# Seven products for eleven more weight chunks, three weight slots before the experts, and the crowded experts' branch behind pair 12

**Profiler page.** How to read it: one execution, slowest core, us unless ns; L and a number is a source line. 1 busy time by engine, 2 the same in 40 slices (tenths; PEclk the granted TensorE clock), 3 DMA queues, 4 the chain that set the end, 5 groups by cost and what they waited for, 6 DMA issues and landing times.

```text
span 3072.2 us, 42452 instructions
## 1 busy us (share of the span) xinstructions
PE 2936.0 (96%) x17806; PEld 2221.8 (72%) x17806; DVE 1233.8 (40%) x2405; ACT 591.0 (19%) x1195; POOL 13.0 (0%) x22
## 2 busy tenths in 40 slices
PE   8999999999999899999898999999999999989999
PEld 5788889768543343343333699986899999967999
DVE  2131455322211111111111475656566666643665
ACT  2110320131211111111111210143210110242210
POOL 0000000000000000000000000000000000000000
PEclk9999999999999999999999999999999999999999
DMA  7333444423699999999999744542344444523341
GB/s 299 124 123 137 169 160 176 148 87 137 279 432 431 431 433 432 430 433 432 432 431 430 305 165 165 206 151 78 114 165 165 174 175 174 209 107 110 137 165 69
DMA packets 39016, 723.69 MB, mean 236 GB/s; under 512 B 4220, under 2 KB 4348, under 8 KB 7504
## 3 DMA queue, kind: packets, MB, share of 16 engines
q1 hardware_dynamic: 35280, 705.73, 57.2%
q0 software_dynamic: 3584, 15.74, 1.5%
HBM read 720.32 MB, written 1.12 MB: 235 GB/s over the span
## 4 chain that ended last, share of the span: by engine, by line
PE 84%; DMA 11%; ACT 2%; DVE 1%; issue 1%; SPq 0%; POOL 0%; ACTq 0%; DVEq 0%
PE ps L568 65%; DMA sb_weights<-stream 11%; PE ps L1416 9%; PE ps L1438 4%; PE ps L1394 2%; PE ps L1358 2%; PE ps L858 1%; DVE sb_x L2346 0%; PE ps L1384 0%; ACT sb_weights L1602 0%; ACT sb_k L1957 0%; DVE sb_h L2102 0%; ACT sb_weights L1683 0%; PE ps L1451 0%; ACT sb_squares L1683 0%
## 5 line engine op out<-in xcount | busy, mean ns | idle before, releaser
L568 PE MATMUL ps<-sb_h,sb_weights 128*128 128x256 f32 (+1 forms) x4240 | 760.2, 336 | 20.4 <-DMA sb_weights<-stream 8.4
L568 PEld LDWEIGHTS ps<-sb_h,sb_weights 128*128 128x128 f32 x4240 | 669.9, 192 | 92.4 <-DVE sb_h L2102 12.9
L1416 PE MATMUL ps<-sb_weights,sb_k 128*64 128x512 f32 x1536 | 340.2, 595 | 15.9 <-DMA sb_weights<-stream 10.1
L2693 DVE TENSOR_TENSOR sb_v<-ps,sb_small 128x256 f32<-128x256 f32 x128 | 48.5, 419 | 671.2 <-PE ps L1384 671.1
L1416 PEld LDWEIGHTS ps<-sb_weights,sb_k 128*64 128x64 f32 x1536 | 106.5, 137 | 218.9 <-issue 200.3
L568 PE MATMUL ps<-sb_a,sb_weights 128*128 128x128 f32 (+1 forms) x1512 | 205.5, 293 | 1.1 <-DVE sb_a L2512 1.1
L1438 PE MATMUL ps<-sb_weights,sb_k 128*64 128x512 f32 x768 | 178.5, 619 | 28.9 <-DMA sb_weights<-stream 28.5
L568 PEld LDWEIGHTS ps<-sb_a,sb_weights 128*128 128x128 f32 x1512 | 192.8, 192 | 8.3 <-issue 1.5
L568 PE MATMUL ps<-sb_v,sb_weights 128*128 128x128 f32 x1600 | 188.5, 275 | 0.0
L568 PEld LDWEIGHTS ps<-sb_v,sb_weights 128*128 128x128 f32 x1600 | 183.5, 192 | 0.0
L568 PE MATMUL ps<-sb_weights 128*128 128x256 f32 x768 | 169.3, 380 | 8.0 <-ACT sb_weights L1602 6.5
(11 more groups left out here) (346 smaller groups left out, 3272.2 us busy)
## 6 DMA issues: line engine op xcount, KB each, us to landing
sb_weights<-stream SPq DMA_DIRECT2D x72, 4096.0 KB, 27.2
sb_weights<-stream SPq DMA_DIRECT2D x142, 2048.0 KB, 7.7
sb_a<-stream SPq DMA_DIRECT2D x24, 4096.0 KB, 27.2
sb_a<-tables POOLq DMA_DIRECT2D x2, 2048.0 KB, 16.9
sb_a<-tables POOLq DMA_DIRECT2D x2, 1536.0 KB, 14.1
sb_weights<-stream SPq DMA_DIRECT2D x2, 1024.0 KB, 8.0
sb_a<-tables POOLq DMA_DIRECT2D x2, 1024.0 KB, 10.1
sb_h<-mem POOLq DMA_DIRECT2D x2, 1024.0 KB, 5.1
```

The source lines that it names most:

```text
L568: ins = pe.matmul(out, lhsT, rhs, start=start, stop=stop, skip_group_check=skip)
L1416: ins = pe.matmul(ps[own[e], :], XG[:, k * PAIR + e * LOT:k * PAIR + (e + 1) * LOT], w[e](k * 512, 512), start=k == 0, stop=k == KT - 1)
L2693: ins = dve.tensor_tensor(by_lot(z, s), by_lot(PS[TURNED[c][0]][:, :], s), bias.unsqueeze(3).broadcast_to([P, 2, 2, LOT]), ALU.add)
```

**Starting point.**

| | before |
|---|---|
| time, median of 3 runs | 3075.27 us (3073.43 to 3080.67) |
| the profiled execution's own time | 3073.98 us |
| its span in the profile | 3072.2 us |
| TensorE busy | 2936.0 us (96%) |
| VectorE busy | 1233.8 us (40%) |
| ScalarE busy | 591.0 us (19%) |
| HBM read | 720.32 MB, 235 GB/s over the span |
| chain that ended last | PE 84%, DMA 11%, ACT 2%, DVE 1%, issue 1% |

**Task.**

```python
# block 1
proj = h @ w_in                                 # qa, ka, va, ra, a_lr, qb, kb, vb, gates
log_a = log_sigmoid(a_lr @ w_lr_up + b_forget) / 16
oa = gla_chunked(qa, ka, va, log_a)             # normed, then times silu(ra)
ob = moba_attention(qb, kb, vb, rel_bias)
x = x + (g_a * (oa @ w_branch_gla) + g_b * (ob @ w_branch_moba)) @ w_out
# block 2
q, k, v, u = split(h @ w_in_2)                  # stick-breaking attention of q, k, v; pooling of u
x = x + ...
for each of 32 experts e, for the tokens that chose it:
    y += gate * ((up + 1) * glu(h @ w1[e]) @ w2[e])
```

**Patch.** Eleven chunks of blocks 1 and 2 (`ka`, two of `va`, `qb`, `kb`, `vb`, two of `ra`; `u2`, `k2`, `v2`) go from `fm` and `tm` to `project_seven`, and the other engines' programs are put in order around them. Before the experts the stream uses three slots; the other two hold the sums. The chunk `u2` comes ahead of `k2` and `v2` in the stream, and homes 1 and 2 of the experts change places. TensorE gives a home back at the first transpose or spread behind its chunk. The crowded experts' branch stands behind pair 12, between two loops.

```diff
+PRE_SLOTS = 3
+PAIRS = E // 2
+PAIRS_FIRST = 12
-    out += [columns(f("w_in_2")[0]), ...
+    out += [columns(f("w_in_2")[0])[[0, 3, 1, 2]], ...
-        HOMES = [A[:, :], WEIGHTS[:, 0:2 * CH], WEIGHTS[:, 2 * CH:4 * CH], WEIGHTS[:, 4 * CH:6 * CH]]
+        HOMES = [A[:, :], WEIGHTS[:, 2 * CH:4 * CH], WEIGHTS[:, 0:2 * CH], WEIGHTS[:, 4 * CH:6 * CH]]
-        late_order = list(range(SLOTS))
+        late_order = [2, 3, 0, 1, 4]
+        PROJECTED = {"b1": [("ka", 0), ("va", 0), ("va", 1), ("qb", 0), ("kb", 0), ("vb", 0), ("ra", 0), ("ra", 1)],
+                     "b2": [("u2", 0), ("k2", 0), ("v2", 0)]}
+        spare = [W[PRE_SLOTS][:, i * 1024:(i + 1) * 1024] for i in range(4)]
...
 TensorE, block 1
-            fm("ka", h, 1, between={0: forget_gates})
-            tm("va", h, 2, between={0: bias_tables, 1: forget_sums})
+            project_seven("b1", 0, forget_gates)
+            project_seven("b1", 1)
+            forget_sums()
+            bias_tables()
+            project_seven("b1", 2)
             keys_and_scores()
-            fm("qb", h, 1, between={0: state_sums})
-            fm("kb", h, 1, between={0: gla_values})
-            tm("vb", h, 1)
+            project_seven("b1", 3)
+            state_sums()
+            project_seven("b1", 4)
+            gla_values()
+            project_seven("b1", 5)
             for g in range(4):
                 banks.wait_emptied(pe, ("gla_o", g))
-            fm("ra", h, 2, between={1: lambda: sums("n_gla")})
+            project_seven("b1", 6)
+            sums("n_gla")
+            project_seven("b1", 7)
...
 TensorE, block 2
-            fm("k2", h, 1, between={1: lambda: first_sums("n_mix2")})
-            tm("v2", h, 1)
-            fm("u2", h, 1)
+            first_sums("n_mix2")
+            for i in range(3):
+                project_seven("b2", i)
...
 TensorE, a pair of experts
-                            if k == 0 and e == 0 and c:
-                                release(ins)
                     if c:
-                        turn(c - 1)
+                        release(turn(c - 1))
                     else:
-                        spread()
+                        release(spread())
-                                if k == 4 * c and n == 0 and e == 0:
+                                if k == 4 * c and n == 0 and e == 0 and c:
                                     release(ins)
...
-            with pe.Fori(0, LAST_PAIR // 2) as d:
+            with pe.Fori(0, PAIRS_FIRST // 2) as d:
                 pair(d, 0, first_lots)
                 pair(d, 1, first_lots)
-            pair(LAST_PAIR // 2, 0, first_lots)
-            results_copied(first_lots, LAST_PAIR)
+            results_copied(first_lots, PAIRS_FIRST)
             pe.wait_ge(sem("counted"), 1)
             with pe.If(pe.value_load(NUMS[0:1, 0:1]) > LOT):
...
-            pair(LAST_PAIR // 2, 1, first_lots)
+            with pe.Fori(PAIRS_FIRST // 2, PAIRS // 2) as d:
+                pair(d, 0, first_lots)
+                pair(d, 1, first_lots)
...
 VectorE, block 1 (the part from the scores on)
-            scale_units("qb", Q[:, 4 * T:], [0], 0.125)
+            project_combine("b1", 4)
+            project_out("b1", 3)
             for c in range(3):
                 for u in range(2):
                     b = banks.wait_filled(dve, ("kv", c, u))
...
-            scale_units("qb", Q[:, 4 * T:], [1], 0.125)
-            scale_units("kb", K[:, 4 * T:], range(2))
-            scale_units("ra", R, range(2))
+            for i in range(4, 7):
+                project_combine("b1", i + 1)
+                project_out("b1", i)
             norm_out("n_gla")
-            scale_units("ra", R, range(2, 4))
+            project_out("b1", 7)
...
 the loader, first two pairs
                 if n == 0:
+                    units_scaled(sp, "k2", 2)
+                    banks.wait_emptied(sp, ("v2", "common", 0))
                     x_added(sp, "w_out2")
                 elif n < 3:
-                    sp.wait_ge(released, (MOE_FIRST - 2, MOE_FIRST)[n - 1])
+                    sp.wait_ge(released, (MOE_FIRST - 1, MOE_FIRST)[n - 1])
```

More of the change, by code:

```diff
@@ L166, in stream_of @@
     out += [up_pairs(f("w_up")[0][:, :FF], f("w_up")[0][:, FF:]), rows_22(f("w_down")[0])]
-    out += [columns(f("w_in_2")[0]), columns(f("w_mem_kv_2")[0]), rows(f("w_out_2")[0])[::-1],
+    out += [columns(f("w_in_2")[0])[[0, 3, 1, 2]], columns(f("w_mem_kv_2")[0]), rows(f("w_out_2")[0])[::-1],
             columns(f("w_mem_q_2")[0]), rows(f("w_mem_o_2")[0])]
@@ L488, in build @@
         PAIR_CHUNKS = [(s, c) for c in range(MOE_CHUNKS) for s in range(2)]
-        late_order = list(range(SLOTS))
+        late_order = [2, 3, 0, 1, 4]
+        loads_early = [sum(1 for c in range(MOE_FIRST) if c % PRE_SLOTS == s) if s < PRE_SLOTS else 0 for s in range(SLOTS)]
         PAIR_FILLS = [4, 3, 3, 3]
@@ new lines, in build @@
+        BY_TOKEN = {"va": lambda t: V[:, t * 1536:t * 1536 + 1024], "vb": lambda t: V[:, t * 1536 + 1024:(t + 1) * 1536],
+                    "v2": lambda t: V[:, 2048 + t * 512:2560 + t * 512]}
+        BY_FEATURE = {"ka": (K, None), "qb": (Q[:, 4 * T:], 0.125), "kb": (K[:, 4 * T:], None), "ra": (R, None),
+                      "u2": (R, None), "k2": (R[:, 4 * T:], None)}
+        for l in ("l0", "l1"):
+            PROJECTED[l] = [(f"{l}_q", 1), (f"{l}_k", 0), (f"{l}_k", 1), (f"{l}_v", 0), (f"{l}_v", 1)]
+            BY_TOKEN[f"{l}_v"] = lambda t: V[:, t * 1024:(t + 1) * 1024]
+            BY_FEATURE[f"{l}_q"], BY_FEATURE[f"{l}_k"] = (Q, None), (K, None)
@@ new lines, in build @@
+        four = [O[:, 0:1024], O[:, 1024:2048], V[:, 2048:3072], EX[:, :]]
+        spare = [W[PRE_SLOTS][:, i * 1024:(i + 1) * 1024] for i in range(4)]
+        FOUR_SPARE = {"b1": spare, "b2": spare, "l0": four, "l1": four}
+        SUMS_AT = {"b1": W[PRE_SLOTS + 1][:, 0:2048], "b2": W[PRE_SLOTS + 1][:, 0:2048], "l0": A[:, 6144:8192], "l1": R[:, 0:2048]}
+        kept_early = [W[PRE_SLOTS + 1][:, 2048 + i * T:2048 + (i + 1) * T] for i in range(4)]
+        kept_late = [TR[:, i * T:(i + 1) * T] for i in range(4)]
@@ new lines, in build, with units_scaled @@
+        PROJECT_KEPT = {"b1": kept_early, "b2": kept_early, "l0": kept_late, "l1": kept_late}
+        BY_LOG = ("n_pool", "n_sb", "l0_nq", "l0_nk", "l1_nq", "l1_nk")
+        SCALED_BEFORE, n_scaled = {}, 0
+        for l in ("b1", "b2", "l0", "l1"):
+            for name, c in PROJECTED[l]:
+                if name in BY_FEATURE:
+                    SCALED_BEFORE.setdefault(name, n_scaled)
+                    n_scaled += 2
+        def units_scaled(eng, name, n):
+            eng.wait_ge(sem("units_scaled"), SCALED_BEFORE[name] + n)
@@ L546, in build, with project_buffers @@
+        def project_buffers(l, i):
+            return [FOUR_SPARE[l][(3 * i + j) % 4] for j in range(3)]
         BY_SEVEN = FT // 2
@@ L1195, in state_sums @@
                     banks.wait_emptied(pe, ("kend", t))
-                for u in range(4):
-                    banks.wait_emptied(pe, ("va", u))
+                for c in range(2):
+                    banks.wait_emptied(pe, ("va", "common", c))
                 for c in range(3):
@@ L1261, in _ @@
             fm("q2", h, 1, norm="n_mix2", between={0: lambda: late_sums("n_mix2")})
-            fm("k2", h, 1, between={1: lambda: first_sums("n_mix2")})
-            tm("v2", h, 1)
-            fm("u2", h, 1)
+            first_sums("n_mix2")
+            for i in range(3):
+                project_seven("b2", i)
             for u in range(2):
-                for n in ("q2", "k2", "v2"):
-                    banks.wait_emptied(pe, (n, u))
+                banks.wait_emptied(pe, ("q2", u))
+            units_scaled(pe, "k2", 2)
+            banks.wait_emptied(pe, ("v2", "common", 0))
             for i in range(8 + 2):
@@ L1841, in _ @@
             late_root("n_mix")
+            project_kept("b1", 0)
+            logs_and_exps()
             for t in range(2):
@@ L1849, in _ @@
             act.wait_ge(sem("small_loaded"), 16)
[L1850 to L1854, removed]
+            project_kept("b1", 1)
             for u in range(2):
@@ L1858, in _, with first_gates @@
                 act.activation(GLA["EN"][:, u * 512:(u + 1) * 512], PS[b][:, :], ACT.Exp, scale=-1 / 16).then_inc(banks.emptied[b], 1)
-            copies_v("va", 2, 1536, rounds=[(1, 0), (1, 1)], late=True)
+            for i, n in enumerate((MIX_HEADS, T5_HEADS, BAND_HEADS)):
+                copy(f"tab{i}", EX[0:n, 0:512] if i == 0 else (EX[0:n, 512:1024] if i == 1 else TR[0:n, 0:512]),
+                     lambda b, n=n: PS[b][0:n, :])
+            project_kept("b1", 2)
             for t in range(2):
                 copy(("kend", t), GLA["KTOK"][:, t * 512:(t + 1) * 512])
+            project_kept("b1", 3)
+            project_kept("b1", 4)
             for g in range(4):
                 copy(("gla_o", g), tile(O, 2 * g, 2))
-            copies_v("vb", 1, 1536, 1024, late=True)
```

(94 more changed lines are left out.)

71 lines of the change are left out of this document (36 added, 35 removed).

**Effect.** Change in run time: -0.35%.

The changed kernel takes 3065.11 us (median of 8 runs, 3060.91 to 3070.09) against 3075.17 us (8 runs, 3073.43 to 3080.67): a ratio of 0.9965, 95% interval 0.9957 to 0.9974, 10 us faster. The profiled execution took 3060.91 us, the lowest of the eight, with a span of 3059.1 us.

A forecast was written before the change was run, and what follows sets the result against it. TensorE was taken to bound the first two blocks and DMA the experts. From 3075 us, terms of 10, 2.5 and 5 us gave 3057.5 us, stated as 3058 us, range 3047 to 3070 us.

The forecast's parts named there:

- Seven products: Blocks 1 and 2: eleven chunks in seven products take 15 to 18 us off TensorE; less 7 us, about 10 us remain.
- the queueing in VectorE's program order: Early chunks: state sums, GLA norm and pooling queue with product outputs; each boundary can cost 0.94 us or a few.
- The experts' start: Start of the experts, where TensorE still leads: the first home comes back before the spread, gaining 2 to 3 us.
- The branch: End of the experts: moved behind the twelfth pair, its stall hides behind 26.76 us of transfers under way, gaining 5 us.

**Why the forecast held in direction, and where its sum was too large.**

The forecast was 3058 us, 17 us less than before, with a range of 3047 to 3070; measured were 3065.1 us, 10 us less. The time lies in the range, but two of the three terms were too large for the changed kernel: its trace shows 5.2, 2.7 and 2.1 us for what the forecast put at 10, 2.5 and 5.

**The main cause of the gain is the experts' part.** With the earlier release and the moved branch alone the kernel took 3067.6 us against 3076.0, 8.4 us less. With the seven products alone it took 3076.2 us, nothing less. Both together give 10 us. The seven products do bring 5.2 us ahead of the experts, but much of it goes again (3.0 us in the changed kernel) at the never-taken branch for crowded experts, where TensorE, whose code they make longer, stops twice.

**Seven products, forecast at 10 us: mis-sized.** The step was that eleven chunks save 15 to 18 us of TensorE, of which about 7 go back in waits. In block 1, from the end of the first norm's sums to the feed-forward part, the eight chunks bring 262.76 us down to 256.65, 6.1 us, with three new waits of 0.94, 1.06 and 1.75 us. In block 2 the three chunks bring nothing: three new waits of 2.52, 0.94 and 1.17 us, 4.63 us together, eat their saving, and the stretch grows by 0.9 us. So 8.4 us went back in waits and 5.2 us remained; by that TensorE saved about 13.6 us (an estimate, the sum of the two; its busy time fell by 13.4 us). Both parts of the term were off, the saving by more than the waits. Four of the six waits were for PSUM banks, TensorE's result buffers: a chunk asked for all four banks ahead of its first product, though it writes the fourth one only at its fifth product. Asking for each bank right before its use removed these four waits (0.94 and 1.06 us in block 1, 2.52 and 0.94 in block 2) and 6.4 us of the two blocks (2.5 and 3.9, each from the end of its first norm's sums), and that kernel took 3059.5 us, 5.6 us less than the changed kernel. The longest of them, 2.52 us, came of two things together: VectorE first applied a norm (a reciprocal of 1.75 us and eight products of 3.26 us) and only then emptied the banks, the queueing in VectorE's program order that the forecast named; and TensorE asked for all of them at once, which it didn't name. With the banks asked for one by one VectorE's order was the same, and the wait was gone.

**The experts' start, forecast at 2 to 3 us: right in mechanism and size in the changed kernel.** The first awaited chunk lands 9.2 us earlier while the experts' first gather begins 6.5 us earlier, so 2.7 us come from the first home (a buffer for weights) given back before the spread. With the experts' part alone it was 1.8 us, and with the seven products alone, without the earlier release, nothing (158.27 us from the gather to that chunk, 158.32 before).

**The branch, forecast at 5 us: mis-sized in the changed kernel.** The step was that the branch's stall of TensorE, 6.73 us, hides behind the transfers under way once it stands behind the twelfth of the 16 expert pairs and not ahead of the last. With the experts' part alone it did: the last chunk began 6.8 us earlier, 5.2 us of it by the moved branch, and no landing was late. In the changed kernel it hid only in part: the last chunk's lateness of 5.1 us went, but the landings lost 3.0 us between pair 12 and pair 16, so that 2.1 us remained. The whole stall is longer than the 6.73 us that the forecast counted. From the last chunk ahead of the branch to the first behind it TensorE took 22.0 us before and 26.2 us now, against 11.9 to 12.0 us at an ordinary boundary. The extra 4.2 us are a second stop of 2.36 us inside the gather of tokens behind the branch, a first stop longer by 0.55 us, and 1.3 us more for the gather's matmuls, which ran at a granted clock of 0.50 up to their end. In the changed kernel without the branch no landing was late.

**Why the sevens alone gave nothing.** With the branch ahead of the last pair they saved 3.8 us up to the landing before it, and then TensorE stopped a second time, for 4.35 us, behind the branch. The seven products add 432 records of TensorE matmuls, so all the code behind them moves, and the second stop depends on where the code lies: with twelve more matmuls in the branch's body, never executed, it vanished, the way from the last chunk ahead of the branch to the first behind it took 22.4 us instead of 25.95, and the median was 3072.1 us instead of 3076.2 (the intervals of the two times overlap). The same twelve matmuls in the changed kernel took the second stop away too; the landings lost 0.9 us instead of 3.0, and it took 3063.1 us. At each stop the trace has a packet of the instruction queue, 0.02 MB, while the weights' transfers go on (429 GB/s in all at the first stop of the changed kernel, whose counts follow):

```profile
q1 hardware_dynamic: 65, 2.13, 99.4%
q8 instruction: 1, 0.02, 1.4%
```

These are packets, MB and share of 16 engines between 1480 and 1485 us; a second packet passes from 1487.65 to 1488.75 us, ahead of the end of the second stop at 1490.08. At all ten stops in the seven kernels that have the branch TensorE goes on 1.3 to 1.9 us after such a packet has landed. The kernels with one stop have a second packet too, 6 to 7 us behind the first, but there the gather runs on through it. That TensorE has run out of code in the one case and not in the other is the reading that fits; no row shows it directly. The Trainium skill, "Runtime: NRT & Kernel Launch", section "Instruction fetch mechanics", says that code comes in blocks of 16 KiB, fetched in sequence, and that "a taken branch whose target isn't in the current 2-page window forces a DMA fetch of the target page before execution can continue". Where the body isn't entered, as here, the branch is such a jump, over its body, and the traces agree: TensorE stops for 7.3 to 8.6 us there in all seven kernels that have it. The same section calls the cost of crossing a block "mostly hidden". Right behind the jump, with the queues full of weights, the runs differ from that: the second stop took 2.36, 3.49 and 4.35 us in the three kernels that have it.

Stalls of nearly the same length lose different amounts of transfer: 26.2 us lost 3.0 in the changed kernel, 26.5 us lost 1.3 in the kernel with late waits for the banks. Part of this the traces show. What the loader waits for is the home given back behind the first chunk after the branch, and in the changed kernel that chunk still ran partly at the lower clock, 9.17 us instead of 7.09, so that the next transfer left 36.2 us after the last chunk ahead of the branch began (1469.27), and not 34.4 (1466.73). The changed kernel, then the one with late waits:

```profile
1495.49 9.17 PE ps L1454 x32
1505.46 0.33 SPq L2993 DMA_DIRECT2D sb_a<-stream  x1
```

```profile
1493.27 7.09 PE ps L1465 x32
1501.16 0.33 SPq L3004 DMA_DIRECT2D sb_a<-stream  x1
```

What stays open: why 23.3 us lost 0.9 where 23.5 us lost nothing; how the first stop of 7.3 to 8.6 us divides between reading the count of tokens and fetching code; and 1.6 us of the 8.4 that the experts' part alone gains, which its trace doesn't show up to the last chunk (its profiled execution was 2.6 us slower than the median of its runs).

**What to carry to other kernels.**

Price a not-taken branch in a loop that streams weights by the whole distance from work to work across it, not by its largest row, and put it where several transfers' worth of time follows it; its length can change with an edit of the code ahead of it, as here, so that a gain elsewhere may seem to vanish. When a chain of products gets several accumulators, ask for each one right before its first write: asking for all ahead of the first made TensorE wait at four boundaries here, up to 2.52 us, for results that it was to overwrite only later. Where a second engine takes over part of the work, look at what its program has ahead of the step that frees the buffer, not at its busy share.

**What the runs showed of the hardware that was not expected.**

The granted clock falls after short waits, and not in each run alike. Behind the wait of 2.52 us in block 2 it stayed at full in the changed kernel and fell in the kernel with the sevens alone, whose code up to there is the same. Windows of the changed kernel (stretch, length, busy by engine, clock, DMA share, GB/s), then of the sevens alone:

```profile
558.50:562.00 3.50, 3.47 (x31) 3.50 (x32) 3.48 (x4) 0.38 (x1) 0.00 (x0) 1.00 0.58 145
562.00:566.00 4.00, 4.00 (x39) 4.00 (x38) 1.23 (x1) 0.43 (x2) 0.00 (x0) 1.00 0.93 397
```

```profile
558.50:562.00 3.50, 2.67 (x15) 2.70 (x16) 3.46 (x7) 0.00 (x0) 0.00 (x0) 0.70 0.48 89
562.00:566.00 4.00, 4.00 (x32) 4.00 (x32) 1.91 (x2) 0.77 (x2) 0.00 (x0) 0.84 0.89 377
```

The stretch from block 1's feed-forward part to block 2's attention took 310.94 us in the one and 312.56 in the other: a wait of 2.52 us cost 1.6 us more. Behind the first stop at the branch, 7.3 to 8.6 us, the clock stood at 0.50, the lower level of 1.2 GHz, and in the kernels with one stop the gather took 5.9 to 6.6 us where it takes 3.6 at 1.00. The changed kernel in its first stop:

```profile
1480.00:1485.00 5.00, 0.43 (x2) 0.43 (x3) 0.00 (x0) 0.00 (x0) 0.00 (x0) 0.50 1.01 429
```

Profiled runs of one and the same code can differ by more than the change is worth: from block 1's feed-forward part to the experts' first gather it took 514.31 us in the changed kernel and 520.09 in the same kernel with twelve matmuls more in the branch's body, far behind. So a change of 2 us is read from the rows of its own stage, not from one run's time.
